# Attention to output projection of the first block: other order of squares, gelus, turns and projection parts

**Profiler page.** How to read it: one execution, slowest core, us unless ns; L and a number is a source line. 1 busy time by engine, 2 the same in 40 slices (tenths; PEclk the granted TensorE clock), 3 DMA queues, 4 the chain that set the end, 5 groups by cost and what they waited for, 6 DMA issues and landing times.

```text
span 2654.6 us, 33063 instructions
## 1 busy us (share of the span) xinstructions
PE 2442.3 (92%) x11846; PEld 1983.5 (75%) x11846; DVE 1487.2 (56%) x2086; ACT 796.5 (30%) x1512; POOL 1130.1 (43%) x867
## 2 busy tenths in 40 slices
PE   8998877389799999999989999889989999999996
PEld 7976755277588888888868887677868888888885
DVE  5984656443565555655564610665555555555556
ACT  4321344513422222222233101443442222222222
POOL 3220130025365555665575424100635555655553
PEclk8998899689999999999999999999989999999998
DMA  5446410011221111111142212100321111111114
GB/s 141 123 134 163 154 40 1 4 56 56 88 60 48 47 47 59 55 51 47 48 152 92 64 32 74 62 1 1 127 68 48 48 54 54 58 47 47 50 58 143
DMA packets 177348, 179.50 MB, mean 68 GB/s; under 512 B 39752, under 2 KB 139976, under 8 KB 177248
## 3 DMA queue, kind: packets, MB, share of 16 engines
q1 hardware_dynamic: 171376, 163.96, 20.4%
q10 hardware_dynamic: 5872, 14.22, 1.6%
HBM read 147.65 MB, written 30.49 MB: 67 GB/s over the span
## 4 chain that ended last, share of the span: by engine, by line
PE 81%; DVE 7%; ACT 5%; issue 3%; POOL 2%; DMA 2%; SPq 0%; ACTq 0%; POOLq 0%; DVEq 0%
PE ps L267 23%; PE ps L269 22%; PE ps L268 22%; PE ps L1546 3%; PE ps L1576 3%; PE ps L1562 2%; ACT ex L1623 2%; PE ps L562 1%; DVE hbuf L513 1%; PE ps L1551 1%; DVE hbuf L2051 1%; PE ps L1437 1%; PE ps L2613 1%; PE ps L2565 1%; PE ps L1452 1%
## 5 line engine op out<-in xcount | busy, mean ns | idle before, releaser
L2051 DVE TENSOR_TENSOR hbuf<-hbuf,ps 128x1024 f32<-128x1024 f32 x320 | 390.7, 1221 | 254.0 <-PE ps L269 233.7
L207 POOL TENSOR_TENSOR wgt<-raw,ones 128x512 fp32r<-128x512 f32 x76 | 86.7, 1141 | 573.1 <-PE ps L269 418.3
L267 PE MATMUL ps<-mlp_dh,mlp_fh 128*128 128x512 f32 x672 | 264.4, 393 | 12.8 <-POOL mlp_dzl L1852 10.0
L269 PE MATMUL ps<-mlp_dh,mlp_fl 128*128 128x512 f32 x672 | 263.3, 392 | 0.0
L268 PE MATMUL ps<-mlp_dl,mlp_fh 128*128 128x512 f32 x672 | 262.7, 391 | 0.0
L1839 POOL TENSOR_TENSOR mlp_s_raw<-mlp_gh_raw,mlp_s_raw 128x512 f32<-128x512 f32 x44 | 57.2, 1299 | 284.1 <-PE ps L269 284.1
L267 PEld LDWEIGHTS ps<-mlp_dh,mlp_fh 128*128 128x128 f32 x672 | 126.6, 188 | 43.7 <-POOL mlp_dzl L1852 10.8
L268 PEld LDWEIGHTS ps<-mlp_dl,mlp_fh 128*128 128x128 f32 x672 | 126.7, 189 | 27.5
L269 PEld LDWEIGHTS ps<-mlp_dh,mlp_fl 128*128 128x128 f32 x672 | 126.5, 188 | 27.7
L1852 POOL TENSOR_TENSOR mlp_dl<-mlp_d_raw,mlp_dh 128x1024 fp32r<-128x1024 f32 x42 | 113.7, 2706 | 46.7 <-ACT mlp_dh L2028 46.7
L1546 PE MATMUL ps<-k,q 64*128 64x512 f32 (+6 forms) x416 | 89.8, 534 | 45.1 <-ACT ex L1623 43.8
(11 more groups left out here) (485 smaller groups left out, 6812.5 us busy)
## 6 DMA issues: line engine op xcount, KB each, us to landing
h<-hbuf SPq DMA_DIRECT2D x24, 512.0 KB, 2.9
mlp_d_raw<-in_w_down SPq DMA_DIRECT2D x21, 512.0 KB, 3.5
mlp_d_raw<-in_w_ffn_out SPq DMA_DIRECT2D x21, 512.0 KB, 3.3
raw<-in_w_in SPq DMA_DIRECT2D x40, 256.0 KB, 3.0
raw<-in_w_out SPq DMA_DIRECT2D x32, 256.0 KB, 2.8
res_b<-h SPq DMA_DIRECT2D x16, 512.0 KB, 4.3
mlp_ul<-in_w_up SPq DMA_DIRECT2D x22, 256.0 KB, 3.1
mlp_uh_raw<-in_w_up SPq DMA_DIRECT2D x22, 256.0 KB, 3.4
```

Of the source, the lines that this page charges most:

```text
L207: nc.gpsimd.tensor_tensor(wh[:, s, :], r, ones[:, 0:1].broadcast_to([P, 512]), ALU.mult).then_inc(w_hi, 1)
L267: pe.matmul(out, lhs[0], rhs[0], start=first, stop=False, skip_group_check=over)
L269: return pe.matmul(out, lhs[1], rhs[0], start=False, stop=last, skip_group_check=over)
L2051: v.tensor_tensor(self.acc[:, i, :], self.acc[:, i, :], src, ALU.add).then_inc(self.s["added"], 1)
```

**Timings so far.**

| | before |
|---|---|
| median of 3 runs | 2657.24 us (2650.01 to 2657.88) |
| profiled execution | 2656.39 us, span 2654.6 us |
| busy in the span: TensorE, VectorE, GpSimd, ScalarE | 92%, 56%, 43%, 30% |
| attention of the first block, TensorE | about 303 to 483.4 us |
| last evacuations of attention on ScalarE (L1609), gap before them | at 476.42, 479.46 us; 2.63 and 2.46 us |
| squares of the attention's output (L385), ScalarE | 8 tiles from 485.38, 1.29 us each (4 squares with their sums) |
| scaling of one tile (L414), VectorE | about 1.06 us |
| transposes of one tile (L436), TensorE | 1.1 us |
| table load ahead of the gelus, ScalarE | 1.28 us |
| sigmoid (L2656), slowest gate (L2775) | 1.11 us, 2.21 us |
| first matmul of the output projection | 577.28 us |
| second half of the projection, waits for weights (L209) | 0.54 and 1.37 us, at 629.11 and 631.45 us |

**Computes.**

```python
o = diff_attention(q1, q2, k1, k2, vh, lam)[:, :, :length]      # 4 heads, 128 wide
o = rms_norm(o, subln_g[l]) * (1.0 - lam_init)                  # per row and head
o = o.transpose(0, 2, 1, 3).reshape(bsz, length, V_COLS)
y = s5_ssm(u...)                                                # 512 wide
y = jax.nn.gelu(y, approximate=False)
y = y * jax.nn.sigmoid(jnp.einsum('blc,cd->bld', y, w_glu[l]) + b_glu[l])
y = rms_norm(y, ssm_out_g[l])
mix = jnp.einsum('blc,cd->bld', jnp.concatenate([o, y], axis=-1), w_out[l])
h_res = h_res + rms_norm(mix, post_mix_g[l])
```

**Change tried.** The four meetings of the engines between attention and projection go; single semaphores take their place. `Turn` is no longer used here. The squares of `o1` are taken on ScalarE beside the attention, two items late, and the gelus between its last evacuations; GpSimd makes the inverse roots. Two tiles are turned before the gated product, two more after each of its first three steps. The squares of `gy` go from VectorE to ScalarE, and GpSimd adds their four chunks, so that 8 matmuls make the row sums. The first half of the projection is done as two parts: the attention's part, copied to `hbuf`, then the gated part, added to it with the row's scale. The second half stays as it was. Slots and addresses are moved accordingly.

```diff
-    slot = R1 + R2 + R0 + R1 + R0
+    slot = R1 + R0 + R2 + R1 + R0
@@ Attention.act
+                    if evacuated:
+                        evacuated(act, n)
@@ new functions
+    def pe_out1_half(pe, part):
+        for i in range(NT):
+            n = OUT1_0 + part * NT + i
+            c = slice(i * P, (i + 1) * P)
+            if part == 0:
+                pe.wait_ge(o_lo, i + 1)
+            def work(bank):
+                for k in range(4):
+                    t = U_O1[0] + 4 * part + k
...
+                    x = (gsh, gsl) if part else (oth, otl)
+                    mm = three(pe, ps[:, bank, :], (x[0][:, k, c], x[1][:, k, c]), (wh[:, s, :], wl[:, s, :]),
+                               k == 0, k == 3)
...
+            pe_step(pe, n, work)
+    def act_out1_first(act, i):
+        n = OUT1_0 + i
+        act.wait_ge(step_done, n + 1)
+        nc.scalar.copy(hbuf[:, i, 0:HALF], ps[:, 3 * (n % 2), :]).then_inc(emptied[n % 2], 1)
+    def dve_out1_second(v, i):
...
+        v.scalar_tensor_tensor(first, ps[:, 3 * (n % 2), :], rst[:, i, 4:5], first, ALU.mult, ALU.add)\
+            .then_inc(emptied[n % 2], 1)
+    def act_o_square(act, n):
+        h, i = att1.items[n]
+        if n:
+            act.wait_ge(o_sq, n)
+        act.wait_ge(att1.s["o_out"], n + 1)
+        nc.scalar.activation(junk_o[:, :], o1[:, i, h * P:(h + 1) * P], ACT.Square, accum_out=stat[:, i, h:h + 1])\
+            .then_inc(o_sq, 1)
+    def pool_o_root(pool, i):
+        pool.wait_ge(o_sq, (NH1 - 1) * NT + i + 1)
...
+    def pool_y_sums(pool):
+        for m in range(1, 4):
+            pool.wait_ge(gel, 4 + m + 1)
...
+            nc.gpsimd.tensor_tensor(ysq[:, m, :], ysq[:, m, :], ysq[:, m - 1, :], ALU.add).then_inc(y_rooted, 1)
+    def act_gained_hi(act, m):
+        act.wait_ge(o_scaled, NT)
+        nc.scalar.activation(gsh[:, m, :], gy[m][:, :], ACT.Copy, scale=sgcol[:, m:m + 1]).then_inc(gyhi, 1)
@@ GpSimd
-        pool_weights(pool, U_GLU, N_BLOCK1)
+        pool_weights(pool, U_GLU, U_O1[1])
+        for i in range(NT):
+            pool_o_root(pool, i)
+        pool_y_sums(pool)
+        pool_weights(pool, U_O1[1], U_O1[1] + 4)
+        pool_y_root(pool)
+        pool_weights(pool, U_O1[1] + 4, N_BLOCK1)
@@ TensorE
         att1.pe(pe)
-        done()
-        turn_o.pe(pe)
-        done()
+        for i in range(2):
+            pe_o_turn(pe, i)
         pe.wait_ge(gylo, 4)
         for m in range(4):
             pe_step(pe, GLU0 + m, fm_work(pe, U_GLU, 4, m, (gyh, gyl), 0, SEQ))
-        done()
+            if m < 3:
+                for i in (2 * m + 2, 2 * m + 3):
+                    pe_o_turn(pe, i)
+        pe_out1_half(pe, 0)
+        pe.wait_ge(y_rooted, 3)
         for i in range(NT):
-            for c in range(4):
-                mm = pe.matmul(ps[:, 6, i:i + 1], ysq[:, c, i * P:(i + 1) * P], ones[:, 0:1],
-                               start=c == 0, stop=c == 3, skip_group_check=True)
+            mm = pe.matmul(ps[:, 6, i:i + 1], ysq[:, 3, i * P:(i + 1) * P], ones[:, 0:1],
+                           start=True, stop=True, skip_group_check=True)
         mm.then_inc(yst, 1)
-        done()
+        pe.wait_ge(gylo, 8)
+        pe_out1_half(pe, 1)
         pe.wait_ge(dve_misc, 4)
-        pe_out(pe, OUT1_0, U_O1, (oth, otl), (gyh, gyl), True, post[0])
+        pe_out(pe, OUT1_H, U_O1, (oth, otl), (gsh, gsl), True, post[0], parts=(1,))
@@ ScalarE
+        def beside(act, n):
+            if n >= 2:
+                act_o_square(act, n - 2)
+        def evacuated(act, n):
+            if n >= len(att1.items) - 2 and gelus[0] < 4:
+                act_gelu(act, gelus[0])
+                gelus[0] += 1
+        att1.act(act, beside, evacuated)
+        for m in range(4):
+            act_y_hi(act, m)
+        for n in (-2, -1):
+            act_o_square(act, len(att1.items) + n)
+        for i in range(2):
+            act_o_hi(act, i)
+        for m in range(4):
+            act_sigmoid(act, m)
+            if m < 3:
+                for i in (2 * m + 2, 2 * m + 3):
+                    act_o_hi(act, i)
+            if m >= 1:
+                act_y_square(act, m - 1)
+        act_y_square(act, 3)
...
+        for i in range(NT):
+            act_out1_first(act, i)
+            if i < 4:
+                act_gained_hi(act, i)
+        act.wait_ge(yst, 1)
+        nc.scalar.activation(stat[:, 0:NT, 4], ps[:, 6, 0:NT], ACT.Copy, scale=1.0 / HALF).then_inc(gel, 1)
@@ VectorE
         att1.dve(v, link)
+        loaded(v, "gb_o")
+        link(v.tensor_scalar(gb_o[:, :], gb_o[:, :], 1.0 - LAM_INIT, None, ALU.mult))
+        for i in range(2):
+            dve_o_scale(v, i)
         for m in range(4):
+            dve_y_lo(v, m)
+        for i in range(2):
+            dve_o_lo(v, i)
         for m in range(4):
+            if m < 3:
+                for i in (2 * m + 2, 2 * m + 3):
+                    dve_o_scale(v, i)
+            dve_gate(v, m)
+            if m < 3:
+                for i in (2 * m + 2, 2 * m + 3):
+                    dve_o_lo(v, i)
...
+        for m in range(4):
+            dve_gained_lo(v, m)
+        v.wait_ge(y_rooted, 4)
         for i in range(NT):
+            dve_out1_second(v, i)
```

More of the change, by code:

```diff
@@ L351, in tm_work @@
         return work
[L354 to L439, removed]
@@ L1624, in act_exp, with act @@
                                      accum_out=psum_l[:, n % 3, m:m + 1]).then_inc(self.s[f"exp{m}"], 1)
-        def act(self, act, beside=None):
+        def act(self, act, beside=None, evacuated=None):
             self.act_exp(act, 0)
@@ L2106, in _program @@
     at1 = at("at1", [P, 3, 4, P], F32, O_X + 41344)
-    yg = at("yg", [P, TC, 4, NCH], F32, O_FREE)
+    yg = at("yg", [P, TC, 4, NCH], F32, O_FREE + 12288)
     att1 = Attention("att1", q1, k1, v1, o1, NH1, P, META, 2, ex1, at1, neglam=lamv[:, 4:5])
[L2110 to L2116, removed]
+    oth = at("oth", [P, 4, SEQ], F32R, O_X + 16384)
+    otl = at("otl", [P, 4, SEQ], F32R, O_X + 32768)
+    gyh = at("gyh", [P, 4, SEQ], F32R, O_X + 49152)
+    gyl = at("gyl", [P, 4, SEQ], F32R, O_H + 16384)
+    gsh = at("gsh", [P, 4, SEQ], F32R, O_X)
+    gsl = at("gsl", [P, 4, SEQ], F32R, O_X + 49152)
+    gy = [at(f"gy{m}", [P, SEQ], F32, (O_FREE, O_FREE + 4096, O_FREE + 8192, 3328)[m]) for m in range(4)]
+    sig = at("sig", [P, 2, SEQ], F32, O_H + 34816)
+    ysq = at("ysq", [P, 4, SEQ], F32, O_FREE + 12288)
     o = O_H + 32768
@@ L2127, in _program @@
     sgcol = at("sgcol", [P, 4], F32, 3072)
[L2128 to L2132, removed]
+    xs_o = at("xs_o", [P, 2, HALF], F32, O_H + 43008)
+    gb_o = at("gb_o", [P, P], F32, O_X + 65536)
+    junk_o = at("junk_o", [P, P], F32, O_X + 47616)
     xh = at("xh", [P, KT_D, SEQ], F32R, O_X)
@@ L2272, in _program @@
     OUT1_0 = GLU0 + 4
-    OUT1_N = 2 * NT
+    OUT1_N = 3 * NT
+    OUT1_H = OUT1_0 + NT
     PLAN2_0 = OUT1_0 + OUT1_N
@@ L2278, in _program, with pe_out @@
     OUT2_0 = PLAN2_0 + len(plan2)
-    def pe_out(pe, base, units, xa, xb, apart, turns, ahead=None):
-        for h in range(2):
+    def pe_out(pe, base, units, xa, xb, apart, turns, ahead=None, parts=(0, 1)):
+        for h in parts:
             for i in range(NT):
@@ L2315, in out_emptied @@
         return wait
+    def pe_out1_half(pe, part):
[7 more added lines that the diff above has]
+                    t = U_O1[0] + 4 * part + k
+                    if i == 0:
+                        pe.wait_ge(w_split, N_IN1 + t + 1)
+                    s = slot[t]
+                    x = (gsh, gsl) if part else (oth, otl)
+                    mm = three(pe, ps[:, bank, :], (x[0][:, k, c], x[1][:, k, c]), (wh[:, s, :], wl[:, s, :]),
+                               k == 0, k == 3)
+                    if i == NT - 1 and k < 3:
+                        mm.then_inc(w_free, 1)
+                if i == NT - 1:
+                    pe.drain().then_inc(w_free, 1)
+                return mm
+            pe_step(pe, n, work)
@@ new lines, in act_out1_first @@
+    def act_out1_first(act, i):
[3 more added lines that the diff above has]
+    def dve_out1_second(v, i):
+        n = OUT1_0 + NT + i
+        first = hbuf[:, i, 0:HALF]
+        v.wait_ge(emptied[n % 2], n // 2)
+        v.wait_ge(step_done, n + 1)
+        v.scalar_tensor_tensor(first, ps[:, 3 * (n % 2), :], rst[:, i, 4:5], first, ALU.mult, ALU.add)\
+            .then_inc(emptied[n % 2], 1)
@@ new lines, in _program @@
+    O_BANK = [2, 5, 6, 7]
+    def act_o_square(act, n):
[7 more added lines that the diff above has]
+        pool.wait_ge(o_sq, (NH1 - 1) * NT + i + 1)
+        nc.gpsimd.tensor_scalar(tmpa[:, i, 0:NH1], stat[:, i, 0:NH1], 1.0 / P, EPS, ALU.mult, ALU.add)\
+            .then_inc(root_eps, 1)
+        eps_added[0] += 1
+        pool.wait_ge(root_eps, eps_added[0])
+        nc.gpsimd.tensor_tensor(rst[:, i, 0:NH1], tmpa[:, i, 0:NH1], mhalf[:, 0:1].broadcast_to([P, NH1]), ALU.pow)\
+            .then_inc(o_rooted, 1)
```

(162 more changed lines are left out.)

**Effect.** New time over old: 0.9843, so faster.

| | before | after |
|---|---|---|
| median | 2657.56 us (4 runs, 2650.01 to 2659.20) | 2613.66 us (4 runs, 2611.42 to 2618.91) |
| ratio, 95% interval | | 0.9843, 0.9818 to 0.9868 |
| profiled execution | 2656.39 us, span 2654.6 | 2615.40 us, span 2613.6 |

The kernel became 44 us faster; 52 were forecast, and 2613.66 us lies in the range of 2595 to 2622.

A forecast was written before the change was run, and what follows sets the result against it. The prediction took the kernel around the change to be bound by serial hand-overs, not TensorE. Its terms, -56 + 2 - 2 + 4 = -52, gave 2605 us, range 2595 to 2622.

The forecast's parts named there:

- forecast minus 56: Between attention's end and the first output projection matmul: projection starts near 38 us after attention instead of 93.9, minus 56 us.
- Turns between the gated steps: In the gated product after attention: it lasts 24 us plus 6 for the turns, counted within the 38 us.
- The row sums between the two parts of the projection's first half: In the projection's first half: row sums now stand between two parts, with a hand-over, plus 2 us.
- 64 matmuls shrinking to 8: Row sums: 64 matmuls become 8, taking 1.7 us by proportion instead of 13.8, already outside the 38 us.
- The two waits for weights in the second half: Projection's second half no longer waits for weights split after its slots come free: two waits of about 1 us, minus 2.
- Squares and gelus in the attention: On ScalarE in attention: four gelus at 2.06 us, a table load and 32 squares of 0.32 us, together plus 4 us.
- the prediction's list of what stands against the gain: Costs set against the saving: gelus with a table load between attention's last evacuations, and squares in ScalarE's queue, plus 4 us.
- The way to a slower kernel: Lockstep in 20 gated and first-half steps, each waiting about 3.3 us: plus 66, 2671 us; chance of slower 0.02.

**Why the prediction was right, with one cost missed.**

**What made the kernel faster: right.** The prediction held that the stretch between attention and output projection is a row of hand-overs in which TensorE is busy for only half of the time, and that the projection would start 38 us after attention instead of 93.9. It started 35.4 us after it, where the kernel before took 94.2: minus 58.8 us, forecast minus 56. This is the main cause of the 44 us. Two parts of it were undone alone. With the squares and gelus behind the attention again, the kernel took 2630.93 us instead of 2613.66, and the gated product began 27.6 us after attention instead of 7.3. With the gain and row sums ahead of the whole projection again, it took 2629.30 us, and TensorE stood idle for 7.2 and 3.7 us between the gated product and the projection. These two cost 17.3 and 15.6 us, together 33 of the 58.8; the rest stands on the two profiles. With all eight turns ahead of the gated product, instead of six between its steps, the time moved by 0.7 us, which is within the spread, though the stretch itself was 5.8 us longer. What the four meetings, at which the engines wait for each other, cost by themselves was not tried.

**The sizes after that: near, one of them by luck.** Turns between the gated steps were to lengthen these by 6 us; 28.1 us against 24.2 make it 3.9. Two tiles' turns took 1.03 us there at a granted clock of 1.00, where before they had taken 2.07 us at 0.50. The row sums between the two parts of the projection's first half were to add 2 us, and this half took 48.9 us against 46.9. For the row sums the prediction counted 64 matmuls shrinking to 8, 1.7 us by proportion. The 64 were records of 32 matmuls, so 16 records remain, and by proportion 13.81 us become 3.5. They took 1.94 us, since they ran at a granted clock of 0.96 instead of 0.50; at 0.50, in the kernel with the row sums ahead of the projection, they took 3.57. That 1.94 is close to 1.7 is luck. The two waits for weights in the second half, 1.9 us together, were to be saved; they are gone, and the stretch in which they stood is 2.4 us shorter.

**Squares and gelus in the attention: over-priced.** The prediction charged 4 us for taking them on ScalarE beside the attention. Attention with them took 1.2 us longer than without them. The squares fall into time in which ScalarE waits for TensorE's transposes, some 97 us in all before the change and 80 after it. The gelus of 2.05 us fill gaps of 2.5 us between evacuations, and TensorE's last matmuls of attention waited 0.41 and 0.89 us for the evacuations that they push back. The Trainium skill (ScalarE: Activation LUTs, What ACT_TABLE_LOAD costs) states 1283 ns for a table load and with a drain about 2.66 us for a switch. The trace agrees with the first, 1.28 us, and not with the second: a copy ended at 493.95 us, the table load began at 493.96 and the gelu at 495.26.

**What was missed: the attention's start.** The step that failed is the prediction's list of what stands against the gain. It priced only the gelus and squares, and put the waits that move with the gelus at nothing. But the change also moves ScalarE's wait for the loads of `yg` and two short columns from behind the attention to ahead of it, and ScalarE must make the first exponential. Its queue held there for 19.7 us in the profile, until a column of 2 KB had landed, 11.9 us after its issue behind the eight `yg` loads; before, the same spot cost 1.8 us. TensorE, with its first scores done, waited with it for 20.6 us. The Trainium skill (PSUM — Partial Sum Buffer, Engine vs sequencer instructions) says that ScalarE's queue is strict first in, first out; the trace agrees, as the exponential had its maximum at hand by 310.5 us and came at 329.6, only after the column. Moving these two waits to the first gelu, and nothing else, took 12.8 us off the changed kernel, to 2600.86 us; adding them alone to the kernel before cost 12.7 us, 2670.04 us. So the main cause of the shortfall is this wait: about 13 us of the change's gain were given back in front of the stretch that it shortens.

**Why the total was near all the same.** By the two profiles: 58.8 saved between attention and projection, 2.4 saved in the second half, 3.6 saved in attention, 2.0 added in the first half, 17.9 lost at the attention's start, 5.6 lost before it, make 39.3, and 1.7 saved later make 41.0. The 5.6 us lie in a stage whose instructions are the same in both kernels. The 3.6 us go with a granted clock in attention of 0.92 in its last two quarters before and of 1.00 and 0.96 after; they do not need the new order of the work, since the kernel before with only the two waits moved ran the exponentials of attention in 162.3 us, where it had taken 166.0. The time came out 8.7 us above the forecast: a missed cost of about 13 us, less 2.8 by which the stretch shrank more than forecast and 2.8 that squares and gelus were charged too much. That these errors lie on opposite sides, so that the total came near the forecast, is luck.

**The way to a slower kernel** that the prediction named, engines in lockstep with a wait of about 3.3 us for a sigmoid and a gate at each of 20 steps, did not come about: TensorE was busy for 27.8 of the 28.1 us of the gated steps and 22.6 of the 22.7 us of the projection's first part, and between the two it paused for 0.26 us. Its price was also too high, since only the four gated steps have a sigmoid and a gate.

**What to carry to other kernels.**

When work is moved forward in an engine's program, look for the waits that move with it: a wait for a load belongs right in front of the first instruction that reads it, and here two waits placed one stage too early cost 13 us though neither load was needed for some 165 us more. Small work of an engine that is idle between its hand-overs can be laid into these gaps at almost no cost: here pieces of 2.05 us in gaps of about 2.5 cost 1.2 us in all. Pieces longer than the gap were not tried. When a product is the sum of two independent parts, the one that is ready can hide the way to the other; here that order was worth about 15.6 us.

**What the runs showed of the hardware.**

A load of 2 KB in single columns, issued behind eight loads of 260 KB each, landed 11.9 us after its issue (8.3 to 12.9 us in the other kernels), and one of the same size issued just ahead of it after 5.4 (5.4 to 5.7). The same 16 row-sum records took 1.94 us in the midst of matmuls, at a granted clock of 0.96, and 3.57 us after 7.2 us of idling, at 0.50. Eight of these float32 matmuls with one column left 16 records. The exponentials of the same attention took 162.3 to 166.7 us in different profiles; those of 165.9 us and more had a granted clock of 0.92 or 0.93 in the second or third quarter, where the others had 1.00 in both. What decides between these was not found.
